# Two halves of a transpose on either side of another, and a reload ahead of a store

**Trace summary.** The page is one execution under the profiler, slowest core; times in us unless marked ns, Lnnn a source line. Parts: engine busy times, 40 slices in busy tenths (PEclk is TensorE's granted clock), DMA queues, the critical chain, the costliest instruction groups (busy, mean ns, idle before and its releaser), DMA issues.

```text
span 871.8 us, 15379 instructions; the slowest of 8 cores (862.4 to 871.8 us)
## 1 busy us (share of the span) xinstructions
PE 783.3 (90%) x5161; PEld 435.9 (50%) x5161; DVE 430.4 (49%) x912; ACT 336.4 (39%) x581; POOL 255.4 (29%) x348
## 2 busy tenths in 40 slices
PE   0267989998899896999999999999999999999995
PEld 0223445544454453555546654665466546654872
DVE  3311476767676776542355325532653165316416
ACT  2134668887686886523202310231023102210210
POOL 1413268766666755542010001000100010001001
PEclk9996999999999999899999999999999999999998
DMA  9999949991239992499714001400140013002201
GB/s 148 153 170 188 147 91 176 189 184 52 89 108 182 184 215 63 115 194 204 123 57 161 1 1 60 159 1 1 64 155 2 1 66 128 1 1 73 74 2 48
DMA packets 49110, 87.83 MB, mean 101 GB/s; under 512 B 9973, under 2 KB 30165, under 8 KB 49002
## 3 DMA queue, kind: packets, MB, share of 16 engines
q0 software_dynamic: 34128, 37.49, 31.3%
q1 hardware_dynamic: 14906, 49.37, 17.2%
HBM read 105.99 MB, written 20.32 MB: 145 GB/s over the span
## 4 chain that ended last, share of the span: by engine, by line
PE 67%; DMA 11%; DVE 7%; issue 5%; ACT 4%; POOL 4%; DVEq 0%; SPq 0%; POOLq 0%; ACTq 0%
PE ps L951 17%; PE ps L924 16%; PE ps L928 16%; PE ps L736 7%; DMA RX<-w_up 3%; DMA W<-w_in 3%; PE ps L889 3%; DMA RX<-xp 2%; PE ps L709 2%; DVE RX L1446 1%; DVE ps L1442 1%; DMA expsink<-sinks 1%; PE ps L781 1%; POOL RX L589 1%; DMA x1d<-RX 1%
## 5 line engine op out<-in xcount | busy, mean ns | idle before, releaser
L1191 ACT ACTIVATE sg<-ps 128x384 f32<-128x384 f32 (+1 forms) x132 | 62.2, 472 | 330.9 <-PE ps L924 330.9
L1471 DVE TENSOR_TENSOR RH<-sg,ps 128x384 bf16<-128x384 f32 (+1 forms) x132 | 70.0, 531 | 174.1 <-PE ps L928 134.1
L951 PE MATMUL ps<-W,RH 128*128 128x512 bf16 x704 | 152.9, 379 | 0.0
L736 PE MATMUL ps<-W,RH 128*128 128x512 bf16 (+1 forms) x552 | 123.5, 376 | 7.1 <-ACT RH L1076 4.3
L951 PEld LDWEIGHTS ps<-W,RH 128*128 128x128 bf16 x704 | 68.8, 98 | 82.4
L549 POOL TENSOR_SCALAR rsP<-mvP 128x1 f32<-128x1 f32 x17 | 14.6, 861 | 292.4 <-DVE mvP L1274 286.0
L924 PE MATMUL ps<-RH,RX 128*128 128x384 bf16 (+1 forms) x528 | 93.1, 320 | 1.3 <-DMA RX<-w_up 0.8
L928 PE MATMUL ps<-RH,RX 128*128 128x384 bf16 (+1 forms) x528 | 92.4, 318 | 0.0
L928 PE MATMUL ps<-RH,WA 128*128 128x384 bf16 (+1 forms) x528 | 91.9, 317 | 0.0
L924 PE MATMUL ps<-RH,WA 128*128 128x384 bf16 (+1 forms) x528 | 91.9, 317 | 0.0
L736 PEld LDWEIGHTS ps<-W,RH 128*128 128x128 bf16 x552 | 54.2, 103 | 64.4 <-issue 25.3
(11 more groups left out here) (170 smaller groups left out, 983.9 us busy)
## 6 DMA issues: line engine op xcount, KB each, us to landing
RX<-w_ada POOLq DMA_DIRECT2D x12, 1024.0 KB, 24.5
RR<-x1d SPq DMA_DIRECT2D x24, 512.0 KB, 3.4
x1d<-RX SPq DMA_DIRECT2D x17, 512.0 KB, 7.2
yp<-RR SPq DMA_DIRECT2D x15, 512.0 KB, 2.7
RX<-xp SPq DMA_DIRECT2D x12, 512.0 KB, 6.2
xa<-x1d SPq DMA_DIRECT2D x10, 512.0 KB, 4.9
W<-w_down POOLq DMA_DIRECT2D x1, 3584.0 KB, 34.7
WA<-w_gate POOLq DMA_DIRECT2D x1, 2816.0 KB, 27.6
```

Of the source, the lines that this page charges most:

```text
L736: ins = e.matmul(out=out[:, 0:w], lhsT=hT[:, k, :], rhs=w_in_sb[:, k, c0:c0 + w], start=(k == 0), stop=(k == 7))
L951: ins = e.matmul(out=bank(b + half), lhsT=hidT[:, f, t * 128:(t + 1) * 128], rhs=wd_sb[:, f, half * 512:(half + 1) * 512], start=(f == 0), ...
L1191: e.activation(out=sg[:, (f % 2) * 384:(f % 2) * 384 + N], in_=bank(2 * (f % 2))[:, 0:N], func=AF.Silu).then_inc(s_si, 1)
L1471: e.tensor_tensor(out=hidT[:, f, 0:N], in0=sg[:, (f % 2) * 384:(f % 2) * 384 + N], in1=bank(2 * (f % 2) + 1)[:, 0:N], op=ALU.mult).then_in ...
```

**Starting point.**

| what | us |
|---|---|
| runs of the kernel | 997.54, 975.77, 873.17 |
| the profiled execution, its time | 873.73 |
| its span, slowest core | 871.8 |
| TensorE (PE) busy | 783.3 (90%) |
| VectorE (DVE) busy | 430.4 (49%) |
| ScalarE (ACT) busy | 336.4 (39%) |
| GpSimd (POOL) busy | 255.4 (29%) |

**Task.**

```python
q, k, v, u, gv = _project(_modulate(yp, mp[0], mp[1]), w_in[l], pos_p, sgu_ln_g[l], sgu_ln_b[l])
mix = jnp.concatenate([_attn_prompt(q, k, v, attn_sinks[l]),
                       _sgu_prompt(u, gv, w_s[l], b_s[l])], axis=-1) @ w_o[l]
yp = _post(yp, mix, mp[2], ln1_g[l], ln1_b[l])
yp = _post(yp, _ffn(_modulate(yp, mp[3], mp[4]), w_gate[l], w_up[l], w_down[l]),
           mp[5], ln2_g[l], ln2_b[l])
```

**Modification.** The turning of x for tile p + 1 is called in two halves. The first (bank 5) waits for the normalised x, gelu_v and the adaLN columns, and is issued before transpose_mix; the second (bank 0) waits for gelu_u and is issued after it, and only it signals. The reload of the third FFN input moves in SyncE's program from behind the store of pass 16 (tile 13) to before the store of pass 15 (tile 12). Its own waits are the same.

```diff
@@ sync_program
                 if p + 1 == PREP_FOR[0]:
                     load_xa(0)
+                if p + 1 == PREP_FOR[2]:
+                    load_xa(2)
...
                 if mixed(p - 2):
                     store_x1(p - 3)
-                for q in (1, 2):
-                    if p == max(PREP_FOR[q - 1] + 1, PREP_FOR[q] - 1):
-                        load_xa(q)
+                if p == PREP_FOR[0] + 1:
+                    load_xa(1)
@@ pe_program
-            def transpose_x(p):
-                e.wait_ge(s_xn, p + 1)
-                if p > 1:
-                    e.wait_ge(s_gl, p - 1)
+            def transpose_x(p, half):
+                if half == 0:
+                    e.wait_ge(s_xn, p + 1)
+                    if p > 1:
+                        e.wait_ge(s_gl, p - 1)
+                        if p - 1 in ADA_IN:
+                            e.wait_ge(s_ada, ADA_NO[ADA_IN[p - 1][-1]])
+                elif p > 1:
                     e.wait_ge(s_gu, p - 1)
-                    if p - 1 in ADA_IN:
-                        e.wait_ge(s_ada, ADA_NO[ADA_IN[p - 1][-1]])
-                for c in range(8):
+                for c in range(4 * half, 4 * half + 4):
                     ins = e.transpose(out=tb(p, c), in_=xn[:, c * 128:(c + 1) * 128], identity=ident[:])
-                ins.then_inc(s_xT, 1)
+                if half:
+                    ins.then_inc(s_xT, 1)
...
+                if p + 1 < NPOS:
+                    transpose_x(p + 1, 0)
                 if late:
                     transpose_mix(p - 1)
                 if p == NPOS:
                     gate_up(0, 1)
                 if p + 1 < NPOS:
-                    transpose_x(p + 1)
+                    transpose_x(p + 1, 1)
```

More of the change, by code:

```diff
@@ L979, in pe_program @@
                 if c == 2:
-                    transpose_x(0)
-            transpose_x(1)
+                    transpose_x(0, 0)
+                    transpose_x(0, 1)
+            transpose_x(1, 0)
+            transpose_x(1, 1)
             spread(0)
```

**Estimate beforehand.** The prediction took TensorE as busy for most of each mixer pass, otherwise waiting for VectorE and ScalarE, and the FFN as TensorE-bound. It summed 5.0 + 0.9 + 2.5 = 8.4 us off 873.5, so 865 us, range 858 to 873.

**After the run.** Change in run time: -0.72%.

The changed kernel took 869.44 us, the median of seven runs (867.13 to 871.2). The ratio to the kernel before, from paired runs, is 0.9928, with a 95% interval of 0.9907 to 0.9948: faster by 4.6 to 8.2 us of 877, 6.3 us by the ratio itself. Runs of before made beside them took 873.17 to 879.46 us, leaving out two disturbed ones of 975.77 and 997.54 us. The change lies inside 2%.

What follows compares the result with a forecast made beforehand.

Steps and rivals of the forecast that it cites:

- The wait: Near the mixer's end, TensorE's 4.96 us wait for the rotation, behind the third FFN input's late reload, is gained whole.
- The slow stretch behind the wait: Eight projection matmuls after the rotation wait take 3.62 us instead of 1.89; about half of at least 1.7 us, 0.9, goes.
- The split: In 13 mixer passes, four transposes run during gelu of u, hiding at most 0.3 us each, about 4 us; 2.5 counted.
- The way the time could have ended on the other side: Held x1 store lands after the close reusing its buffer, VectorE waits as before, mixed rows cost 0.2 us a pass: 876 us.
- The FFN: The FFN behind the mixer is TensorE-bound and should only start sooner; no gain of its own counted.

**Why the prediction was right in its direction and too large in its sum.**

**Main cause, shown.** The time fell because the reload of the third FFN input no longer stood behind a store in SyncE's program. In the kernel before, the store had to wait until GpSimd had finished the rows of the pass, at 336.36 us, and the reload followed it at 336.90:

```profile
334.01 2.35 POOL L594 TENSOR_TENSOR RX<-RX,lnv 128x1024 f32<-128x1024 f32 x1
336.43 0.32 SPq L418 DMA_DIRECT2D x1d<-RX  x1
```

VectorE waited 6.48 us for that reload and TensorE 4.96 us for what VectorE did next. With the reload moved alone the kernel was 4.6 us faster (ratio 0.9947, 0.9926 to 0.9968); with everything of the change except the reload it was 0.9 us faster (0.9990, 0.9974 to 1.0005), and the long wait was there again, 5.38 us. With both, 6.3 and 6.6 us faster in two sessions (0.9928 and 0.9924).

**The wait, forecast as 4.96 us gained whole: right.** Pass 16, from its turning of q and k on TensorE to that of pass 17, fell from 20.79 to 16.04 us, 4.75 us, in the median of the cores. It took 16.03 us in each of three further profiles with the moved reload (the reload alone, the mixed rows turned first, the changed kernel once more), and with the split alone it stayed at 20.84 us.

**The slow stretch behind the wait, forecast as 0.9 us, half of it: the size came out about right by luck.** The prediction expected half of a stretch at half clock to go. In the profile of the changed kernel it went on all eight cores, in a second one on seven. A window of 20 us shows it, in the kernel before, core 5 (busy us of the engines, then the granted clock, DMA share and GB/s):

```profile
340.00:360.00 20.00, 15.04 (x97) 7.80 (x95) 12.76 (x34) 11.31 (x18) 10.41 (x14) 0.83 0.10 39
```

and in the kernel after, core 6:

```profile
340.00:360.00 20.00, 17.79 (x153) 10.07 (x151) 12.78 (x36) 13.80 (x21) 11.39 (x14) 1.00 0.36 100
```

The mean granted clock rises from 0.83 to 1.00. That by itself would be worth more than 0.9 us: eight projection matmuls took 3.62 us and now take 1.89 us. But as TensorE was no longer slow, a wait came up that the slow stretch had covered: 1.94 us for VectorE to modulate the third FFN input. Pass 17 as a whole shortened from 11.75 to 11.02 us, 0.7 us. With the reload moved alone there was a slow stretch on four of eight cores, behind that wait of 1.96 us; pass 17 took 12.7 us there and 11.03 us on the four others.

**The split, forecast as 2.5 us: too large, and the step that failed.** The prediction hid up to 0.3 us of transposes in each of 13 passes and counted 2.5 of the 4 us, with a delay of 0.3 us to the mixed rows as the only cost. With the split alone (the reload back in its old place) the kernel gained 0.9 us, and the interval ends at 2.3 us. TensorE's wait for gelu of u did shrink, from 6.4 us in 13 passes to 2.7 us in 12. But a wait that shrinks helps only in a pass that TensorE sets. In the changed kernel passes 5 and 10 to 13 became 0.2 to 0.4 us shorter; passes 3, 4, 6 and 9 kept their length within 0.1 us. For pass 4 the waits of the kernel after, 127 to 144 us, show where the gain went:

```profile
ACT RH L1170 <- POOL nmrg L558: 0.9, 1, 0.9
ACT RX L1204 <- POOL nmr L558: 0.9, 1, 0.9
...
PE ps L740 <- ACT RH L1084: 0.4, 1, 0.4
PE ps L734 <- ACT RH L1166: 0.2, 1, 0.2
```

TensorE waits 0.4 us less for gelu of u (0.6 before in this stretch) and 0.4 us for ScalarE's modulated x instead, a wait that the kernel before did not have there. ScalarE waits for GpSimd's terms of the norm. That this chain sets the pass is read from the rows, not shown by an experiment. Pass 14 became longer in every kernel with the split: on cores at full clock it took 16.4 to 16.7 us, and 15.6 to 16.2 without the split, one core apart that took 16.7. There TensorE had a new wait of 0.5 us for gelu of v. With the mixed rows turned ahead of both halves that wait was gone, but the pass moved by 0.2 us only and the total stayed the same (0.9927). What the rows show is again a chain beside TensorE. TensorE's scores start 3.90 us after ScalarE's gelu of v in every kernel, and gelu of v comes behind a normalisation that waits for GpSimd's term; ScalarE waits 0.6 us for it without the split and 1.1 us with it. GpSimd itself goes from the first gating product of the pass before to this term in 9.82 us, on core 6 of the kernel before and of the changed one alike, with the issue of three weight loads in between. So the split brought TensorE to pass 14 sooner, and the chain did not come sooner with it. This too is read from rows; no experiment moved GpSimd's work. A stretch at half clock adds some 1.5 us to this pass (17.6 to 18.4 us), but the number of cores that have one, two before and four with the reload alone, five and two in two profiles of the changed kernel, goes with no part of the change.

**The way the time could have ended on the other side did not happen.** It needed two things: the store held behind the reload landing after the close that reuses its buffer, and mixed rows that cost 0.2 us a pass. The held store went out at 327.11 us, landed 8.1 us later, and the close started at 336.70 us without waiting for it. That left 1.5 us on this core. Over the four profiled kernels with the moved reload it landed 1.0 to 4.8 us before the close, on all 32 cores, so there was no wait, but not much room either. And turning the mixed rows first or between the halves made no difference (17.25 and 17.24 us in pass 12).

**The FFN, forecast only to start sooner: right.** TensorE's wait for the last pieces of w_up was 2.4 us in the mean of the cores before and 2.4 us after, though the FFN began 5 us sooner; those loads are issued when the mixer ends (the first of them at 374.0 us on core 5 before and at 366.5 us after), and so moved with it.

Sum: forecast 8.4 us, measured 6.3 (4.6 to 8.2). The reload's share was forecast as 5.9 us and came to 4.6 us alone (2.8 to 6.5), which does not exclude the forecast; the split's was forecast as 2.5 us and came to 0.9 us alone (0.4 us slower to 2.3 us faster), which does.

**What to carry to other kernels.**

In a queue that runs in order, a transfer is as late as the latest wait in front of it. Look at each reload's issue time beside the last read of its buffer; here they were 9.2 us apart. Then look at what the move holds up: here a store, which had been ready and now went out behind the reload, and which landed with 1.0 us to spare on the tightest core. The Trainium skill, in the section "Optimization Strategy" of "Perfetto Trace Analysis", tells to take the gaps of the busiest engine and find which semaphore update ended each; here that led from TensorE's 4.96 us through VectorE's 6.48 us to a store issued 0.47 us ahead of the reload.

A short wait that recurs in each pass is worth its length only in the passes that the waiting engine sets. Look in each pass for its next wait, for another engine: what the first wait gives can come back there, as the 0.4 us of pass 4 and the 0.5 us of pass 14 did. Where a step needs two inputs that come at different times, two calls with a wait each gave all of the gain, in either order.

**What the runs showed of the hardware.**

The half clock of TensorE (1.2 instead of 2.4 GHz) followed waits unevenly. After the wait of 5.0 to 5.7 us in the kernel before it came on all eight cores, with a granted clock of 0.83 or 0.91 over 340 to 360 us. After a wait of 1.96 us in the kernel with the reload alone it came on four of eight cores, with the same instructions and the same wait. In the changed kernel, with a wait of 1.94 us at the same place, it came on none of eight, in its second profile on one, and with the mixed rows turned first on one. Why the same wait does it on one core and not on the next was not found.

The Trainium skill, in "TensorE: Matmul & The Clock Gate", section "Loop structure matters more than you think", shows a loop in which TensorE waits long for a DMA before each matmul and the matmul then runs at the lowered clock. This trace agrees for the wait of 4.96 us, which was for VectorE, itself held up by a DMA: eight projection matmuls behind it took 3.62 us instead of 1.89 us.

The start of pass 3 to the first FFN matmul took 239.1 us in one profile of the changed kernel and 237.9 us in the next. A difference of 1 us between two single profiles of this kernel therefore says nothing by itself.
